# Shift and scale weights of the first modulation loaded and handed on in three pieces instead of two halves

**Profiler page.** The page is one execution under the profiler, slowest core; times in us unless marked ns, Lnnn a source line. Parts: engine busy times, 40 slices in busy tenths (PEclk is TensorE's granted clock), DMA queues, the critical chain, the costliest instruction groups (busy, mean ns, idle before and its releaser), DMA issues.

```text
span 1476.7 us, 28614 instructions
## 1 busy us (share of the span) xinstructions
PE 1399.9 (95%) x10795; PEld 1176.2 (80%) x10795; DVE 954.3 (65%) x1782; ACT 594.8 (40%) x1172; POOL 244.4 (17%) x269
## 2 busy tenths in 40 slices
PE   4999999999999999998999999999999999999997
PEld 4788888899988878875666666567899988899976
DVE  2223373489957475546666666667799974899846
ACT  4322442144443322234555555564454421354510
POOL 1000220155500000010111010000054400455100
PEclk8999999999999999999999999999999999999999
DMA  9997263233332224248999998885123324333431
GB/s 313 371 378 262 76 193 103 64 87 87 114 107 87 101 72 150 77 152 314 339 338 349 339 343 309 306 293 162 50 72 88 113 72 136 90 90 89 132 101 64
DMA packets 182877, 257.75 MB, mean 175 GB/s; under 512 B 11403, under 2 KB 103313, under 8 KB 182746
## 3 DMA queue, kind: packets, MB, share of 16 engines
q1 hardware_dynamic: 182746, 255.97, 51.9%
HBM read 248.05 MB, written 7.88 MB: 173 GB/s over the span
## 4 chain that ended last, share of the span: by engine, by line
PE 58%; issue 21%; DVE 9%; DMA 4%; ACT 3%; SPq 2%; POOL 2%; ACTq 0%; DVEq 0%; POOLq 0%
PE ps L1198 17%; PE ps L576 14%; PE ps L329 6%; PE ps L2193 4%; PE ps L2258 3%; DVE ring_lo L1190 3%; PE ps L2205 2%; DMA ring_raw<-in_ffn_w_in_dram 2%; PE ps L580 2%; PE ps L2239 2%; PE ps L1572 2%; DMA wada<-in_w_ada_dram 1%; PE ps L2278 1%; PE ps L2292 1%; PE ps L313 1%
## 5 line engine op out<-in xcount | busy, mean ns | idle before, releaser
L1190 DVE TENSOR_TENSOR ring_lo<-ring_raw,ring_hi 128x512 fp32r<-128x512 f32 x293 | 268.8, 949 | 69.9 <-ACT ring_hi L1178 60.8
L1178 ACT ACTIVATE ring_hi<-ring_raw 128x512 fp32r<-128x512 f32 x326 | 188.2, 621 | 177.5 <-DMA ring_raw<-in_ffn_w_out_dram 93.9
L576 PE MATMUL ps<-ring_hi,f 128*128 128x512 f32 x704 | 219.1, 393 | 3.3 <-DVE ring_lo L1190 3.3
L1198 PE MATMUL ps<-hhi,ring_hi 128*128 128x288 f32 x588 | 175.2, 298 | 6.2 <-DVE tmp L1395 2.7
L1198 PE MATMUL ps<-hlo,ring_hi 128*128 128x288 f32 x588 | 173.5, 295 | 0.0
L576 PEld LDWEIGHTS ps<-ring_hi,f 128*128 128x128 f32 x704 | 133.0, 190 | 31.2 <-DVE ring_lo L1190 3.8
L576 PE MATMUL ps<-ring_lo,f 128*128 128x512 f32 x352 | 137.9, 392 | 0.0
L1198 PE MATMUL ps<-hhi,ring_lo 128*128 128x288 f32 x456 | 134.5, 295 | 0.0
L2193 PEld LDWEIGHTS ps<-ident,k_ring 128*128 128x128 f32 x832 | 91.8, 142 | 52.7 <-issue 34.9
L2193 PE MATMUL ps<-ident,k_ring 128*128 128x128 f32 x832 | 120.1, 281 | 9.1 <-DVE KC L2496 4.2
L1198 PE MATMUL ps<-sumhi,ring_hi 128*128 128x288 f32 x396 | 118.7, 300 | 5.7 <-DVE tmp L1395 4.1
(11 more groups left out here) (297 smaller groups left out, 2918.3 us busy)
## 6 DMA issues: line engine op xcount, KB each, us to landing
wada<-in_w_ada_dram SPq DMA_DIRECT2D x18, 2048.0 KB, 14.3
ring_raw<-in_ffn_w_in_dram SPq DMA_DIRECT2D x140, 256.0 KB, 3.0
k_ring<-in_cache_diff_k_dram SPq DMA_DIRECT2D x128, 256.0 KB, 4.3
v_ring<-in_cache_diff_v_dram SPq DMA_DIRECT2D x124, 256.0 KB, 4.5
ring_raw<-in_ffn_w_out_dram SPq DMA_DIRECT2D x88, 256.0 KB, 3.4
k_ring<-in_cache_win_k_dram SPq DMA_DIRECT2D x16, 768.0 KB, 5.4
v_ring<-in_cache_win_v_dram SPq DMA_DIRECT2D x16, 768.0 KB, 6.9
w<-in_w_qkv_dram SPq DMA_DIRECT2D x21, 512.0 KB, 3.7
```

The lines of the kernel that those rows point to most:

```text
L576: m = nc.tensor.matmul(ps[:, bank, :], x, w, start=(first and n == 0), stop=(last and n == 2), skip_group_check=True)
L1178: eng.activation(hi_of(g, i)[:], raw_of(g, i)[:], ACT.Copy).then_inc(sem("g_hi"), 1)
L1190: eng.tensor_tensor(lo_of(g, i)[:], raw_of(g, i)[:], hi_of(g, i)[:].bitcast(F32), ALU.subtract).then_inc(sem("g_lo"), 1)
L1198: m = nc.tensor.matmul(ps[:, bank, 0:TH], w, x, start=(first and n == 0), stop=(last and n == 2), skip_group_check=True)
```

**Starting point.**

| what | value |
|---|---|
| median of three runs | 1476.46 us (1475.49 to 1479.03) |
| profiled execution: its own time, its span | 1478.58 us, 1476.7 us |
| TensorE (PE) busy over the span | 1399.9 us, 95% |
| VectorE (DVE), ScalarE (ACT), GpSimd (POOL) busy | 954.3, 594.8, 244.4 us |
| mean granted TensorE clock | 0.988 of full speed |
| moved by DMA from 0 to 110 us | 38.92 MB, mean 354 GB/s |
| waits of ScalarE's whi (L298) for a weight DMA, 18 to 135 us | 12.0 us in two, longest 6.7 us |

**Reference program.**

```
mod = (silu(c) @ w_ada + b_ada)              # w_ada: 1024 x 9216, float32
sh1, sc1, g1, sh2, sc2, g2, sh3, sc3, g3 = split(mod, 9)
h = x * (1 + sc1) + sh1
x = layer_norm(alpha * x + 0.5 * g1 * ((silu(h @ w_gate) * (h @ w_up)) @ ffn1_w_out))
h = x * (1 + sc2) + sh2;  x = layer_norm(alpha * x + g2 * (mixers(h) @ w_o))
h = x * (1 + sc3) + sh3;  x = layer_norm(alpha * x + 0.5 * g3 * swiglu(h, ffn2_w_in, ffn2_w_out))
```

**Modification.** The two halves become three pieces: blocks 0 and 1, blocks 2 and 3, blocks 4 to 7. Pieces 0 and 1 have their own loads (1 MB for shift, 1 MB for scale each), products, row copies, turns and bias additions. The load order is: piece 0, two feed-forward chunks, piece 1, piece 2. On TensorE the modulation products of piece 1 stand ahead of the feed-forward products of piece 0, and the turns of piece 1 behind them. The sample columns stay in two halves. Pieces 0 and 1 share a buffer of before, so the counts that later loads wait for grow by two.

```diff
+        PIECES = ((0, 2), (2, 2), (4, 4))
+
+        def piece_blocks(p):
+            return range(PIECES[p][0], sum(PIECES[p]))
+
+        def half_ends(p):
+            return sum(PIECES[p]) % 4 == 0
...
-            for half in range(2):
+            for p in range(len(PIECES)):
                 for i in range(MODS_AHEAD):
-                    first_row(i, half)
-                if half == 0:
+                    first_row(i, p)
+                if p == 0:
                     split_hi(in1, 0, 0)
-                eng.wait_ge(sem("mods"), MODS_AHEAD * (half + 1))
-                upper(4 * half)
-                if half == 0:
+                eng.wait_ge(sem("mods"), MODS_AHEAD * (p + 1))
+                blocks = piece_blocks(p)
+                upper(blocks[0])
+                if p == 0:
                     split_hi(in1, 1, 1)
-                for d in range(4 * half + 1, 4 * half + 4):
+                for d in blocks[1:]:
                     upper(d)
                     lower(d - 1)
-                lower(4 * half + 3)
+                lower(blocks[-1])
+                if not half_ends(p):
+                    continue
+                half = blocks[-1] // 4
...
         def standard_first():
 
             pe = nc.tensor
-            for half in range(2):
+            for p in range(len(PIECES)):
+                if p != 1:
+                    for i in range(MODS_AHEAD):
+                        first_products(i, p)
                 for i in range(MODS_AHEAD):
-                    first_products(i, half)
-                for i in range(MODS_AHEAD):
-                    first_turn(i, half)
-                if half == 1:
+                    first_turn(i, p)
+                if p == 0:
+                    for i in range(MODS_AHEAD):
+                        first_products(i, 1)
+                if p == 2:
                     ada_products(MODS_AHEAD, 0)
-                for k in range(4 * half, 4 * half + 4):
+                for k in piece_blocks(p):
                     for gu in range(2):
                         if k == 0:
                             pe.wait_ge(in1.lo, gu + 1)
                         pe.wait_ge(sem("step_hlo"), k + 1)
                         block_products(in1, gu, k, hhi, hlo, k, DB, 2 * gu, 0)
+                if not half_ends(p):
+                    continue
+                half = k // 4
...
+        def ada_count(n):
+            return n + MODS_AHEAD * (len(PIECES) - 2)
+
         def mod_count(i):
-            return i + 1 + MODS_AHEAD
+            return i + 1 + MODS_AHEAD * (len(PIECES) - 1)
...
+        def first_weights(i, p):
+
+            k0, n = PIECES[p]
+            wide = wada[2 * (k0 // 4) + i][:].rearrange("p a n -> p (a n)").rearrange("p (k n) -> p k n", k=DB)
+            return wide[:, :, k0 % 4 * P:(k0 % 4 + n) * P]
+
+        def first_landed(i, p):
+            return sem("apart_landed") if p == 1 else sem(f"ada_landed{2 * (p // 2) + i}")
+
+        def first_load(i, p):
+            k0, n = PIECES[p]
             wa = w_ada.rearrange("l (k p) n -> p (l k) n", p=P)
-            dst = wada[n][:].rearrange("p a n -> p (a n)").rearrange("p (k n) -> p k n", k=DB)
-            src = wa[:, :, i * D + half * (D // 2):i * D + (half + 1) * (D // 2)]
-            nc.sync.dma_start(dst, src).then_inc(sem(f"ada_landed{n}"), 16)
-
-        def first_products(i, half):
+            src = wa[:, :, i * D + k0 * P:i * D + (k0 + n) * P]
+            nc.sync.dma_start(first_weights(i, p), src).then_inc(first_landed(i, p), 16)
+
+        def first_products(i, p):
             pe = nc.tensor
-            n = 2 * half + i
-            w = wada[n][:].rearrange("p a n -> p (a n)").rearrange("p (k n) -> p k n", k=DB)
-            pe.wait_ge(sem(f"ada_landed{n}"), 16)
+            k0, n = PIECES[p]
+            w = first_weights(i, p)
+            pe.wait_ge(first_landed(i, p), 16 * (MODS_AHEAD if p == 1 else 1))
+            o = first_place(p)
             for k in range(DB):
-                for j in range(4):
-                    m = pe.matmul(ps[32 * j:32 * j + 32, 4 + i, half * P:(half + 1) * P], cT[:, k, :],
+                for j in range(n):
+                    m = pe.matmul(ps[32 * j:32 * j + 32, 4 + i, o:o + P], cT[:, k, :],
                                   w[:, k, j * P:(j + 1) * P], start=(k == 0), stop=(k == DB - 1),
                                   tile_position=(0, 32 * j))
             m.then_inc(sem("ada_used"), 1)
...
-        def first_row(i, half):
+        def first_place(p):
+            return p * P
+
+        def first_row(i, p):
             eng = nc.scalar
-            n = 2 * half + i
-            eng.wait_ge(sem("ada_used"), n + 1)
-            if half:
-                eng.wait_ge(sem("mod_turned"), i + 1)
-            eng.activation(modrow[:, i * P:(i + 1) * P], ps[:, 4 + i, half * P:(half + 1) * P],
+            rows_ = slice(0, 32 * PIECES[p][1])
+            o = first_place(p)
+            eng.wait_ge(sem("ada_used"), 2 * p + i + 1)
+            if p:
+                eng.wait_ge(sem("mod_turned"), 2 * (p - 1) + i + 1)
+            eng.activation(modrow[rows_, i * P:(i + 1) * P], ps[rows_, 4 + i, o:o + P],
                            ACT.Copy).then_inc(sem("mod_row"), 1)
 
-        def first_turn(i, half):
+        def first_turn(i, p):
             pe = nc.tensor
-            pe.wait_ge(sem("mod_row"), 2 * half + i + 1)
-            pe.transpose(ps[:, 6 + i, half * P:(half + 1) * P], modrow[:, i * P:(i + 1) * P],
-                         ident[:]).then_inc(sem("mod_turned"), 1)
-
-        def first_vector(i, half):
+            n = 32 * PIECES[p][1]
+            o = first_place(p)
+            pe.wait_ge(sem("mod_row"), 2 * p + i + 1)
+            pe.transpose(ps[:, 6 + i, o:o + n], modrow[0:n, i * P:(i + 1) * P], ident[0:n, 0:n]).then_inc(sem("mod_turned"), 1)
+
+        def first_vector(i, p):
...
             if n >= 4:
-                eng.wait_ge(sem("ada_used"), n - 3)
+                eng.wait_ge(sem("ada_used"), ada_count(n - 3))
...
             eng.dma_start(xstok[:], x_sample.rearrange("b s d -> (b s) d")).then_inc(sem("x_landed"), 16)
-            for half in range(2):
+            for p in range(len(PIECES)):
                 for i in range(MODS_AHEAD):
-                    first_load(i, half)
-                if half == 0:
+                    first_load(i, p)
+                if p == 0:
                     for gu in range(2):
                         standard_load(0, gu)
```

More of the change, by code:

```diff
@@ L380, in first_modulate @@
             eng = nc.vector
-            for half in range(2):
+            for p in range(len(PIECES)):
                 for i in range(MODS_AHEAD):
-                    first_vector(i, half)
-                if half == 0:
+                    first_vector(i, p)
+                if p == 0:
                     split_lo(in1, 0, 0)
-                eng.wait_ge(sem("mods"), MODS_AHEAD * (half + 1))
-                for d in range(4 * half, 4 * half + 4):
+                eng.wait_ge(sem("mods"), MODS_AHEAD * (p + 1))
+                for d in piece_blocks(p):
                     eng.wait_ge(sem("step_hhi"), d + 1)
@@ L395, in first_modulate @@
                         split_lo(in1, 1, 1)
+                if not half_ends(p):
+                    continue
+                half = d // 4
                 ds_, hs = first_half(half)
@@ L403, in first_pool @@
             eng.wait_ge(sem("cols"), 2)
-            for half in range(2):
-                eng.wait_ge(sem("mods"), MODS_AHEAD * (half + 1))
+            for p in range(len(PIECES)):
+                if not half_ends(p):
+                    continue
+                half = piece_blocks(p)[-1] // 4
+                eng.wait_ge(sem("mods"), MODS_AHEAD * (p + 1))
                 ds_, hs = first_half(half)
@@ L483, in quarters_scalar @@
             eng = nc.scalar
-            eng.wait_ge(sem("ada_used"), 2 * NM)
+            eng.wait_ge(sem("ada_used"), ada_count(2 * NM))
             for d in range(DB):
@@ L872, in apart_upper @@
             eng = nc.scalar
-            eng.wait_ge(sem("apart_landed"), 48)
+            eng.wait_ge(sem("apart_landed"), 48 + 16 * MODS_AHEAD)
             for n in range(3):
@@ L1502, in ffn_pool @@
                     fuse_affine(2)
+        def ada_count(n):
+            return n + MODS_AHEAD * (len(PIECES) - 2)
         def mod_count(i):
-            return i + 1 + MODS_AHEAD
+            return i + 1 + MODS_AHEAD * (len(PIECES) - 1)
         def turned_count(i):
             return mod_count(i) - sum(1 for k in GATES if k <= i)
-        def first_load(i, half):
-            n = 2 * half + i
+        def first_weights(i, p):
[6 more added lines that the diff above has]
+            k0, n = PIECES[p]
             wa = w_ada.rearrange("l (k p) n -> p (l k) n", p=P)
-            dst = wada[n][:].rearrange("p a n -> p (a n)").rearrange("p (k n) -> p k n", k=DB)
-            src = wa[:, :, i * D + half * (D // 2):i * D + (half + 1) * (D // 2)]
```

(40 more changed lines are left out.)

**Forecast.** The load queue and a chain through all engines were taken to bound the start together. Some 3.5 us gained, then taken back by a new wait, left -1 to +2 us, likely +0.7: 1477.2 us, range 1474.2 to 1480.2.

**Effect.** New time over old: 1.0052, so slower.

| | before | after |
|---|---|---|
| median | 1477.12 us (6 runs) | 1485.46 us (6 runs) |
| ratio to before, 95% interval | | 1.0052 [1.0033, 1.0072] |
| profiled execution, span | 1476.7 us | 1484.3 us |
| scale products end and turn starts (last piece of the first half) | 27.98 | 35.63 (turn at 37.41) |
| first feed-forward product (L313) | 32.55 | 35.56 |

What follows compares the result with a forecast made beforehand.

Steps and rivals of the forecast that it cites:

- Piece 0 can be multiplied at 20.7 and its hlo is ready near 27: Start of the kernel: piece 0's modulation products run right after the token transposes at 20.7, its hlo ready near 27.
- The products of piece 1 start near 27.5, because they need as many bytes as ScalarE's whi did at 28.20: TensorE, first half: piece 1's modulation products start near 27.5, judged by bytes landed ahead of whi at 28.20.
- They take half of 3.07 us: Piece 1's modulation products take half the 3.07 us that 64 slow products took before, ending at 29.0.
- The first products start 3.5 us earlier: Feed-forward products of blocks 0 and 1 end near 32, against a start at 32.55 before: some 3.5 us gained.
- The turn of piece 1 stands behind these products and costs 3.8 us: Piece 1's turn waits behind the first feed-forward products; turn to hlo costs 0.8 us plus 3 us of modulation.
- The 24 products of the second token half take 3.2 to 5.8 us, by the clock: First half's last feed-forward products: 3.2 us at full clock, 5.8 at the low one, ending between 41.5 and 44.6.
- All that follows hangs on this end, one for one: The shift in the end of the 24 products passes fully into kernel time: -1 to +2 us, likely +0.7.
- The way to a slower time was a clock that stays low through the first half, and rows of 1 KB that take a fifth longer: 4.3 us: First half: low clock and slower piece loads add +2.1 and +2.2 us, giving 1480.8; slower by over 0.3% had chance 0.08.

**Why the prediction was wrong.**

The prediction was 1477.2 us (1474.2 to 1480.2), no change that could be measured, with a chance of 0.08 for slower by over 0.3%; the kernel took 1485.46, 7.7 us more than before by the ratio. The main cause is the loads and the wait for them. The two feed-forward chunks, in the slowest rows, run ahead of the second piece of modulation weights (piece 1, blocks 2 and 3), the rows of the pieces are shorter, and the list of TensorE makes every feed-forward product wait for that piece. So the load on which the first half hangs ended at 30.58 instead of 24.91 us. With the loads and waits of before put back under the work in pieces, the second pair of feed-forward chunks started 2.7 us late instead of 6.3, and the kernel took 2.2 us more than before, which can't be told from no change. The kernel before with only its loads changed, shift and scale each waiting for their own, started that pair 4.1 us late, 3.2 of it from the first half, and took 5.4 us more in all.

- **Piece 0 can be multiplied at 20.7 and its hlo is ready near 27.** Half right. The products started at 20.81, but hlo (the rest of the modulated tokens) of block 0 was written by 28.7 and that of block 1 by 30.2. It did not matter, as TensorE was behind another wait.
- **The products of piece 1 start near 27.5, because they need as many bytes as ScalarE's whi did at 28.20.** This step failed: they started at 30.58, 3.1 us later. whi, ScalarE's rounded copy of a chunk, started at 28.20 right behind the row copies, so it did not mark a landing; the first chunk had landed at 27.7 (issued at 10.14, 17.6 us to landing). It waits for only the first of the two chunks, and piece 1 now stands behind both: 0.5 MB more, an estimated 1.6 us at the rates of these windows. The bytes also go more slowly: 349 GB/s in rows of 1 KB, where rows of 2 KB had moved 383 to 387, and 312 to 315 with the chunks' 512-byte rows in the window. And all products of piece 1 wait for both of its loads: shift's had landed at 26.2, a little sooner than foretold, scale's at 30.54. With the same loads in the kernel before, scale's was there at 29.55; what makes the last 1.0 us stays open.
- **They take half of 3.07 us.** This failed too: they took 5.05 us, 3.5 more, for two reasons. The 64 products of the row belonged to scale alone, and piece 1 has 64 again, 32 each for shift and scale, and shift's 32 stand behind the load only because of the common wait (by estimate some 2 us, which no run tried). And two blocks fill two of the four column groups, so an instruction took twice the time: at the full clock 32 took 2.0 us, as 64 had before. With every one issued a second time into the empty groups, 128 took 4.89 us against 5.05. Together the two steps put the end of these products at 29.0; it was 35.63, 6.6 us off, nearly the whole error.
- **The first products start 3.5 us earlier.** Wrong as a result of the two steps before it: they started at 35.56, 3.0 us later than the 32.55 of before.
- **The turn of piece 1 stands behind these products and costs 3.8 us.** Right: 37.41 to 41.20. With the turn put ahead of them the kernel was 3.1 us less late at the second pair.
- **The 24 products of the second token half take 3.2 to 5.8 us, by the clock.** Right as a mechanism and too narrow a view: all 36 products behind the wait were exposed to it and took 7.65 us, and with the shorter idle time 5.04. Here the low clock cost 2.6 us. The clock had fallen during piece 1's wait (0.50 from 27 to 33), came back before the first twelve products (1.00 from 36 to 39), and fell again with the 3.8 us of idle time (0.71 from 39 to 42, 0.50 from 42 to 45).
- **All that follows hangs on this end, one for one.** Right as far as it can be read: 6.35 us at the end of the first half's products, 6.33 at the second pair. Behind that the profiled executions differ among themselves by more than the effect: the span after the change had lost another 1.3 us, but the kernel before with only the new loads and own waits, 4.1 us late at the second pair, had a span 3.6 us shorter than before (1473.1, 1476.7). So nothing is read from the later 1.3 us.
- **The way to a slower time was a clock that stays low through the first half, and rows of 1 KB that take a fifth longer: 4.3 us.** The outcome came, but not in this way. The clock was low twice, with the full clock between. The 1 KB rows were about a tenth slower (349 against 383 to 387 GB/s); no run shows a fifth. What was missing is the order of the chunks, the common wait and the cost of half-filled groups.

How the loss divides is known only roughly. At the second pair the loads alone gave 4.1 us and the work in pieces alone 2.7, together 6.8 against 6.3, but this agreement proves little: neither of the two runs has the common wait that the changed kernel has. With a common wait for all 128 products, the loads alone gave 8.1. The order of the loads and the length of their rows were not split cleanly either: with piece 1 ahead of the chunks again the changed kernel got 2.2 us back there, and the loads of before, in long rows, got 1.4 more, in which a fall of the clock has a part.

**What to carry to other kernels.**

When a load is cut so that a first part comes early, look at what then comes last: with a full queue, every byte put ahead of the second part delays it, and if an engine's list places the second part's work ahead of the first part's users, nothing is gained early and all is paid late. Give each load its own semaphore, so that work whose weights are there does not wait for others: here 32 products stood 4.3 us behind a load that they did not need. Products packed into column groups cost by how many go into one group and not by their count, so half the blocks may cost the whole time. Put a small turn that starts a long chain ahead of the bulk work that could hide it.

**What the runs showed of the hardware.**

- A full queue on 16 DMA engines moved 383 to 387 GB/s in windows with rows of 2 KB, 349 in a window with rows of 1 KB, and 302 to 315 in windows with rows of 512 bytes (some of these also hold longer rows). The engines were busy in all (DMA share 1.05 to 1.18), so rows of 1 KB cost more than rows of 2 KB. The Trainium skill (DMA: Bandwidth & Descriptors, Why small descriptors are slow (HBM only)) tells of a fixed overhead for every packet. The order of these three rates agrees with it.
- The same pauses did not always bring the same granted clock. From 50 to 55 us two runs had the same work (3.37 us busy in both) after the same half end of 45.76: the changed kernel with the turn of piece 1 put first kept the full clock and did the products of blocks 4 to 7 without loss; the kernel before with only the new loads, each product waiting for its own load, fell to 0.68 from 55 to 60 and lost 0.9 us. Differences of about 1 us in a mark can come from this alone.
- An instruction into an empty column group was free: 64 more of them changed neither 3.69 nor 5.05 us by more than 0.2.
